# Products that nobody reads, put into TensorE's waits between stages and in the routing

### What does this kernel compute?

```python
for l in range(2):
    mod = silu(c) @ w_mod[l] + b_mod[l]
    sh1, sc1, g1, sh2, sc2, g2 = split(mod, 6)
    h = rms_norm(x, norm_mix_g[l]) * (1 + sc1) + sh1
    x = x + g1 * hybrid_mixer(h, w_in[l], ...)       # w_in is 1024 x 7686
    h = rms_norm(x, norm_ffn_g[l]) * (1 + sc2) + sh2
    if l == 0:
        f = (silu(h @ wg) * (h @ wu)) @ wd           # hidden width 2816
    else:                                            # 8 experts, hidden width 3584
        top_val, top_idx = top_k(h @ w_router, 2)
        gate = sum(one_hot(top_idx) * softmax(top_val))
        f = sum(gate[e] * ((silu(h @ wg[e]) * (h @ wu[e])) @ wd[e]) for e in range(8))
    x = x + g2 * f
return rms_norm(x, final_norm_g)
```

### What does the change do?

TensorE gets a helper that issues `count` full f32 products of `ones` (128x128) and `tri` (128x512) into a PSUM bank that nothing reads at that time. It is called at nine places: at the start behind each of the waits for 12 to 15 added blocks of `w_mod`, behind the second `sum_columns` of the start, behind the last `sum_columns` ahead of each later `turn_x`, twice in the routing and once behind the gather of expert 0. The helper waits for nothing and signals nothing. No other engine's program changes.

```diff
+            def keep_busy(bank, count):
+                for _ in range(count):
+                    mm(ps[:, bank, :], ones[:], tri[:].rearrange("p i s -> p (i s)"), start=True, stop=True)
...
                 last.then_inc(router_raw, 1)
                 pe.wait_ge(router_copied, 1)
                 thin_turn(NE).then_inc(router_mm, 1)
+                keep_busy(5, 2)
                 pe.wait_ge(member_done, 1)
...
                     last = mm(ps[:, 7, 2 * NE:3 * NE], ones[:], table[:, 1, j, 1:NE + 1], start=j == 0, stop=j == NT - 1)
                 last.then_inc(rank_mm, 1)
+                keep_busy(5, 2)
...
                 gather(e0 + 1)
+                keep_busy(1, 1)
                 expert(0, fresh=True)
...
             turn_x(0)
             sum_columns(0, 0)
+            for unit in range(12, 16):
+                pe.wait_ge(mod_used, unit)
+                keep_busy(1, 1)
             sum_columns(0, 1)
+            keep_busy(1, 2)
             mixer(0)
             sum_columns(1, 1)
+            keep_busy(5, 3)
             turn_x(1)
             dense()
             sum_columns(2, 1)
+            keep_busy(7, 5)
             turn_x(2)
             mixer(1)
             sum_columns(3, 1)
+            keep_busy(5, 6)
             turn_x(3)
             router()
```

### What does the profiler show before the change?

The page is one execution under the profiler, slowest core; times in us unless marked ns, Lnnn a source line. Parts: engine busy times, 40 slices in busy tenths (PEclk is TensorE's granted clock), DMA queues, the critical chain, the costliest instruction groups (busy, mean ns, idle before and its releaser), DMA issues.

```text
span 2000.0 us, 30976 instructions
## 1 busy us (share of the span) xinstructions
PE 1884.7 (94%) x10098; PEld 1604.0 (80%) x10098; DVE 1533.5 (77%) x1905; ACT 1242.6 (62%) x1607; POOL 105.3 (5%) x165
## 2 busy tenths in 40 slices
PE   3889998999998899999799999999999999999996
PEld 3778986789997788877688888888888888888885
DVE  6765767655556755675699898999989999899998
ACT  2444543455555454444478787787878878788784
POOL 2232000000000430000100000000000000000000
PEclk8989999999999999999799999999999999999998
DMA  9875667556664854665399999998999989999993
GB/s 291 289 215 153 190 220 238 170 171 181 186 200 149 241 159 118 207 228 165 135 337 382 316 390 343 361 378 320 385 343 361 377 321 388 337 370 373 326 379 130
DMA packets 327332, 541.09 MB, mean 271 GB/s; under 512 B 20499, under 2 KB 140105, under 8 KB 327257
## 3 DMA queue, kind: packets, MB, share of 16 engines
q1 hardware_dynamic: 318354, 534.85, 77.8%
q10 hardware_dynamic: 8552, 5.15, 0.9%
q0 software_dynamic: 352, 0.12, 0.1%
HBM read 538.96 MB, written 1.09 MB: 270 GB/s over the span
## 4 chain that ended last, share of the span: by engine, by line
PE 84%; DVE 7%; issue 3%; POOL 2%; ACT 2%; DMA 1%; ACTq 0%; SPq 0%; DVEq 0%
PE ps L1198 25%; PE ps L1200 24%; PE ps L1199 24%; PE ps L1552 2%; DVE mod L1733 1%; PE ps L1402 1%; PE ps L1357 1%; PE ps L1529 1%; DVE w_lo L1723 1%; DMA raw<-in_w_mod 1%; POOL stat L667 1%; PE ps L1239 1%; PE ps L1377 1%; ACT w_hi L962 1%; DVE merged L1842 1%
## 5 line engine op out<-in xcount | busy, mean ns | idle before, releaser
L1944 DVE TENSOR_TENSOR e_lo<-e_raw,e_hi 128x1024 fp32r<-128x1024 f32 x672 | 786.4, 1219 | 29.0 <-ACT e_hi L1085 12.0
L1085 ACT ACTIVATE e_hi<-e_raw 128x1024 fp32r<-128x1024 f32 x672 | 704.5, 1062 | 160.4 <-PE ps L1200 160.3
L1198 PE MATMUL ps<-e_hi,xg_hi 128*128 128x512 f32 x896 | 355.0, 396 | 1.4 <-issue 1.4
L1200 PE MATMUL ps<-e_hi,xg_lo 128*128 128x512 f32 x896 | 349.9, 390 | 0.0
L1199 PE MATMUL ps<-e_lo,xg_hi 128*128 128x512 f32 x896 | 349.6, 390 | 0.0
L1723 DVE TENSOR_TENSOR w_lo<-raw,w_hi 128x1024 fp32r<-128x1024 f32 x184 | 219.6, 1199 | 104.7 <-ACT w_hi L962 100.8
L1198 PE MATMUL ps<-ht_hi,w_hi 128*128 128x256 f32 x864 | 250.8, 290 | 3.2 <-DVE ht_lo L1708 2.2
L1199 PE MATMUL ps<-ht_lo,w_hi 128*128 128x256 f32 x864 | 246.2, 285 | 0.0
L1200 PE MATMUL ps<-ht_hi,w_lo 128*128 128x256 f32 x864 | 246.1, 285 | 0.0
L962 ACT ACTIVATE w_hi<-raw 128x1024 fp32r<-128x1024 f32 x184 | 188.7, 1034 | 78.7 <-PE ps L1200 50.2
L1200 PEld LDWEIGHTS ps<-e_hi,xg_lo 128*128 128x128 f32 x896 | 168.6, 188 | 36.2
(11 more groups left out here) (231 smaller groups left out, 2385.7 us busy)
## 6 DMA issues: line engine op xcount, KB each, us to landing
e_raw<-in_w_exp_gate SPq DMA_DIRECT2D x224, 512.0 KB, 5.4
e_raw<-in_w_exp_up SPq DMA_DIRECT2D x224, 512.0 KB, 6.0
e_raw<-in_w_exp_down SPq DMA_DIRECT2D x224, 512.0 KB, 5.3
raw<-in_w_in SPq DMA_DIRECT2D x136, 512.0 KB, 5.1
raw<-in_w_mod SPq DMA_DIRECT2D x96, 512.0 KB, 5.2
raw<-in_w_ff_gate SPq DMA_DIRECT2D x22, 512.0 KB, 4.7
raw<-in_w_ff_up SPq DMA_DIRECT2D x22, 512.0 KB, 4.0
raw<-in_w_ff_down SPq DMA_DIRECT2D x22, 512.0 KB, 4.4
```

What stands on the lines that cost most here:

```text
L1085: A(e_hi[:, hl, :], e_raw[:, slot, :], copy).then_inc(e_high, 1)
L1198: mm(dst, lhs[0], rhs[0], start=start, stop=False)
L1200: return mm(dst, lhs[1], rhs[0], start=False, stop=stop)
L1944: TT(e_lo[:, k % HE, :], e_raw[:, k % RE, :], e_hi[:, k % HE, :].bitcast(F32), ALU.subtract)\
```

### How fast was the old version?

| what | value |
|---|---|
| median of 3 runs | 2000.57 us |
| the profiled execution's own time | 2001.92 us |
| its span | 2000.0 us |
| TensorE busy | 1884.7 us (94%) |
| VectorE busy | 1533.5 us (77%) |
| ScalarE busy | 1242.6 us (62%) |
| mean granted clock of TensorE over the span | 0.974 |
| chain that ended last | PE 84%, DVE 7%, issue 3%, POOL 2%, ACT 2%, DMA 1% |

### What was expected?

Where the change acts, TensorE was taken to wait and then work at 1.2 GHz. Gains at start, turnings, gather and first expert make 11.5 us, less 0.5 us for overhanging products: 1989.6 us, range 1984 to 1996.

### Did it help?

New time over old: 0.9967, so close to no change.

The kernel with the change takes 1995.56 us (median of 17 runs, 1990.28 to 1998.35); the kernel before, run beside it on the same chip, takes 2001.59 us (17 runs, 1998.90 to 2003.51). The ratio is 0.9967 with a 95% interval of 0.9960 to 0.9975: faster by 0.33%, about 6.6 us. The prediction was 1989.6 us, a gain of 11. Gains in us are worked out from the ratio, here and in the experiments; the two medians lie 6.0 us apart here, and in the experiments up to 1.5 us further apart than the ratio says.

The account below looks back on a forecast made before the run.

Parts of the forecast that it names:

- The gather: Whole first gather of the routing, at granted clock 0.50: full clock takes it from 7.06 to 3.52 us, 3.5 us gained.
- Turning x before the router: Its 6.58 us would about halve, but ScalarE and VectorE follow block by block, so some 1.5 us gained.
- The ranks: In the routing: gain nothing, since VectorE is busy with other work until they end.
- The opening of expert 0: The first expert's opening products, at the lower clock before the change, give some 1.5 us.
- the start: Second column sum of 3.57 us halves, 1.8 us; with part of the slow first products behind it, 2.5 us in all.
- the two earlier turnings: Turnings of x earlier than the router's: 2.5 us gained at the two.
- The way to a slower kernel: Sparse products do not hold the clock, take 1.7 us each, bursts outlast waits: 2013 us; slower by over 0.2%: 0.03.

### Why was the prediction right in its direction and too high in its size?

**The main cause.** TensorE worked at 1.2 GHz in the routing of layer 1, where each token is sent to its experts, because it had waited between short pieces of work, and the first gather of tokens stood on the path at that clock. With the extra products only before the router's turning of x and in the routing, the kernel took 1992.53 us against 2001.60 us (ratio 0.9962, 0.9949 to 0.9975), which is 7.6 us and, within the intervals, all that the whole change gives (6.6 us, ratio 0.9967, 0.9960 to 0.9975). In the traces the gather went from 7.06 to 3.76 us, and turning x (32 products with diagonal matrices, which transpose and scale it) from 6.58 to 3.84 us. With the same calls over one column instead of 512 the kernel took 2001.24 us and the gather 7.1 us, so it is the work in the array that buys this, through the clock.

The Trainium skill, "TensorE: Matmul & The Clock Gate", Part 1, "What's actually happening", says that the array's clock passes a gate set by how busy the array has been of late, and that the slow state is the default, which activity lifts. The runs agree: with 512 columns the granted clock was 1.00 in the gather, with one column 0.50. The same part says that this gate knows only two settings, half rate and full rate; in the traces half a gather took 3.62 us at the one, 1.95 us at the other, and 3.34 us where the clock changed within it.

**The gather, forecast at 3.5 us: right.** Expert 0 started 5.2 us behind the gather's start instead of 8.5 us, 3.3 us won.

**Turning x before the router, forecast at 1.5 us because ScalarE and VectorE follow block by block: right.** The turning itself got 2.7 us shorter, but the turned logits came 9.2 us behind its start instead of 10.8 us, 1.5 us won.

**The ranks, forecast at nothing: right.** From the turned logits to the gather, the stretch in which each token's rank among its expert's tokens is counted, it was 6.73 us before and 6.74 us after, at twice the clock: VectorE's other work ends last there, 2.35 us of it to make the low part of the tokens' values (`hl`).

**The opening of expert 0, forecast at 1.5 us: right.** The lead over the kernel before grew from 4.3 us at its first product to 6.0 us at the end of the span, 1.6 of these 1.7 us within its first 3.6 us, where the kernel before had its products at 1.2 GHz (0.63 us each instead of 0.39 us).

**Step that failed, the start, forecast at 2.5 us: nothing.** I took it that the products fill four fifths of each wait and so hold the clock, and that a faster start stays won. Neither can be relied on. At the start the four products, at the 0.85 us each that I reckoned with, are 3.4 us of a wait of 7.38 us, less than half. In the change's profiled execution a pause of 1.64 us, for a weight block that landed late, came between two extra products, the clock fell, and the fourth product took 2.07 us. In another execution, of a kernel with products only at the start and before the two earlier turnings, the blocks landed evenly and the clock held; the first products ran 3.2 us ahead, 0.9 us of it through the blocks alone, which landed sooner. Of the 3.2 us half went in a wait of 2.47 us (1.08 us before) for the low parts of the next weights, the other half at 1.2 GHz behind that wait, and at 55 us nothing was left.

**Step that failed, the two earlier turnings, forecast at 2.5 us: 0 to 0.5 us.** The clock was restored as foreseen, and at the turning before the dense stage the last low part of the normed x was made 7.9 us behind the turning's start instead of 9.4 us, 1.5 us won. It was given back within 19 us of the turning's start, at the lower clock: TensorE reached the next weights early and waited 1.83 us for them (0.82 us before); its products behind that wait still started 1.5 us earlier, but the first 3.4 us of them were at 1.2 GHz, where the kernel before had the full clock, and the same 48 products took 7.35 us instead of 5.85 us. This happened in all three traced kernels that fill that wait (waits of 1.83, 1.82 and 1.81 us). That the longer wait brings the clock down is read from this order; no run changed the wait alone. From that turning to the end of the dense stage the change won 0.00 us, and from the turning before layer 1's mixer to the end of that mixer 0.45 us (0.01 and 0.36 us in the two other kernels). There the products behind the turning's stage started 1.5 us earlier too (9.81 instead of 11.34 us behind its start); further on, the kernel after had a granted clock of 0.83 in the stretches 655 to 665 and 690 to 700 us, where the kernel before had 1.00, and 1.00 from 665 to 680 us, where the kernel before had 0.89. The kernel with products at the start and these two turnings alone took 2001.00 us against 2001.60 us, ratio 0.9998 (0.9989 to 1.0006).

So the terms from the router's turning on came out at 6.5 us together in the trace, where 6.5 us had been forecast for them, and the 5 us of the other places were the excess. The measured 1995.56 us lie only 0.4 us inside the upper end of the forecast range. The way to a slower kernel, bursts that outlast their waits at 1.2 GHz, showed itself only at the start, where two products took 3.76 us instead of the 1.7 us reckoned with.

**What stays open.** Whether the products at the start cost a little: without them the kernel took 1993.94 us (ratio 0.9969, 0.9957 to 0.9981), with them 1995.56 us (0.9967, 0.9960 to 0.9975), and the intervals lie on each other. No run has the products at the start by themselves. Whether the 1.9 us that the routing's five products alone won in the gather are the rule is open, since one of eleven executions was traced. Why the clock falls behind one short wait and not behind another of the same length is not settled either.

### What carries over to other kernels?

Filling TensorE's waits pays where slow products stand on the path behind them and what follows can use the time; look for a window with the granted clock at 0.50 and TensorE busy throughout, then ask what the next stage waits for. Where the next stage waits for weights that are still being split or landing, a faster stretch becomes a longer wait, and the clock can fall again right behind that wait, as it did here behind waits of 1.83 and 2.47 us. The filling must be real work for the array (the calls over one column gave nothing), and it should end before the producer does. A chain of waits is best filled as a whole: here its two halves, each alone, gave 3.0 and 1.2 us of 7.6 us.

### What did the runs show of the hardware that was not expected?

- In the gather the clock stayed down, or fell, while the profile counts TensorE as busy. Through the whole gather of the kernel before, TensorE is busy for 6.87 of 7.00 us, and the granted clock stays at 0.50. With only the routing's five products in place the clock fell in the middle of the gather, in a stretch in which TensorE was busy 4.00 of 4.00 us (granted clock 0.55). With the six products before the router as well, the same gather stayed at 1.00.
- It fell behind very short waits. In the routing of the kernel before, the router's products ran at the full clock until 984 us; after waits of 0.5 and 2.0 us, with 0.3 us of products between them, the granted clock was 0.60 over 985 to 991 us and 0.50 from there on. Window of the kernel before (length, busy us of TensorE and its weight loads, VectorE, ScalarE and GpSimd, granted clock, DMA share, GB/s):

```profile
985.00:991.00 6.00, 2.30 (x10) 2.21 (x10) 5.67 (x18) 4.08 (x5) 1.80 (x1) 0.60 0.30 87
```

- The mean granted clock does not tell the time. Products at the start and the two early turnings raised it from 0.974 to 0.977 and gave nothing; those around the router and in the routing raised it to 0.980 and gave 7.6 us; all of them together 0.984, and no more than that.
